# A transformer program on one core: the unread matmuls ahead of the transposes at three block boundaries

## The diff under test

The call of spin ahead of the transposes is taken out of pre_pe. It issued seven matmuls of the identity with a constant, into a bank that the transposes write afterwards without reading it. The one matmul behind the transposes stays, and raw_pe, with its own calls of spin, is as it was.

```diff
     def pre_pe(pe, n):
         pe.wait_ge(g["const"], 48)
-        spin(pe, W[3][:], 7)
         for t in range(NT):
             for half in range(2):
                 pe.wait_ge(n_["hn"], 4 * (n - 1) + 2 * t + half + 1)
```

## What the kernel has to compute

```python
def rms_norm(x, g):
    xf = x.astype(jnp.float32)
    y = xf * lax.rsqrt(jnp.mean(xf * xf, -1, keepdims=True) + EPS)
    return (y * g.astype(jnp.float32)).astype(x.dtype)

    for i in range(DEPTH):                      # DEPTH = 2
        a = rms_norm(h, norm_g[i, 0])
...
        h = h + rms_norm(a, norm_g[i, 1])
        f = conv_ffn(rms_norm(h, norm_g[i, 2]), ffn_w_up[i], ffn_conv_w[i], ffn_conv_b[i], ffn_w_down[i])
        h = h + rms_norm(f, norm_g[i, 3])
    return h
...
def hybrid_layer(x, ...):
    h = rmsnorm(x, pre_norm_w)
...
    return x + rmsnorm(out, post_norm_w)
```

## Where the time went without the edit

| what | before |
|---|---|
| time, median of 3 runs (lowest to highest) | 1062.79 us (1062.23 to 1063.73) |
| the profiled execution: its time, its span | 1062.33 us, 1060.5 us |
| PE busy | 1032.5 us, 97% of the span |
| DVE, ACT, POOL busy | 667.5, 556.7, 415.4 us |
| the chain that ended last, PE's share | 88% |
| granted clock of PE, mean | 0.998 |

### Its profile

The page is one execution under the profiler, slowest core; times in us unless marked ns, Lnnn a source line. Parts: engine busy times, 40 slices in busy tenths (PEclk is TensorE's granted clock), DMA queues, the critical chain, the costliest instruction groups (busy, mean ns, idle before and its releaser), DMA issues.

```text
span 1060.5 us, 21783 instructions
## 1 busy us (share of the span) xinstructions
PE 1032.5 (97%) x8214; PEld 948.2 (89%) x8214; DVE 667.5 (63%) x1101; ACT 556.7 (52%) x1010; POOL 415.4 (39%) x282
## 2 busy tenths in 40 slices
PE   9899999999999999899999999999999999999997
PEld 7799699999988998699999997899999999999996
DVE  4555767677667666776766755766676555554445
ACT  5455665555555554756555565644543355554443
POOL 1000234433352233334333464865654375533331
PEclk9999999999999999999999999999999999999999
DMA  8333465665543444265656524333213244446551
GB/s 326 121 117 129 138 214 187 194 197 177 175 164 121 157 138 140 90 227 181 205 177 208 161 102 151 109 121 106 95 61 120 81 137 151 151 138 217 189 182 46
DMA packets 45992, 161.75 MB, mean 153 GB/s; under 512 B 5232, under 2 KB 5488, under 8 KB 45808
## 3 DMA queue, kind: packets, MB, share of 16 engines
q1 hardware_dynamic: 44784, 156.79, 45.0%
q0 software_dynamic: 1152, 4.19, 1.3%
HBM read 159.91 MB, written 1.05 MB: 152 GB/s over the span
## 4 chain that ended last, share of the span: by engine, by line
PE 88%; DVE 4%; POOL 3%; ACT 2%; issue 1%; DMA 1%; SPq 0%; DVEq 0%; ACTq 0%
PE work L399 14%; PE work L401 13%; PE work L400 13%; PE work L1764 9%; PE acc L399 6%; PE acc L400 6%; PE acc L401 5%; PE work L2486 4%; PE work L2498 3%; PE acc L2498 2%; POOL low L368 1%; PE acc L2015 1%; PE acc L2029 1%; PE acc L2031 1%; PE work L991 1%
## 5 line engine op out<-in xcount | busy, mean ns | idle before, releaser
L368 POOL TENSOR_TENSOR low<-raw,high 128x1024 fp32r<-128x1024 f32 x109 | 264.6, 2431 | 285.1 <-ACT high L357 282.6
L368 DVE TENSOR_TENSOR low<-raw,high 128x1024 fp32r<-128x1024 f32 (+2 forms) x184 | 271.8, 1485 | 159.1 <-ACT high L357 159.0
L357 ACT ACTIVATE high<-raw 128x1024 fp32r<-128x1024 f32 (+2 forms) x293 | 299.6, 1031 | 43.0 <-DMA raw<-in_w_out 26.1
L399 PE MATMUL work<-xh,high 128*128 128x256 f32 (+1 forms) x1032 | 290.1, 281 | 0.8 <-DVE low L368 0.8
L400 PE MATMUL work<-xl,high 128*128 128x256 f32 (+1 forms) x1032 | 288.0, 279 | 0.0
L401 PE MATMUL work<-xh,low 128*128 128x256 f32 (+1 forms) x1032 | 287.9, 279 | 0.0
L399 PEld LDWEIGHTS work<-xh,high 128*128 128x128 f32 (+1 forms) x1032 | 193.3, 187 | 8.1 <-issue 4.9
L400 PEld LDWEIGHTS work<-xl,high 128*128 128x128 f32 (+1 forms) x1032 | 193.4, 187 | 1.7
L401 PEld LDWEIGHTS work<-xh,low 128*128 128x128 f32 (+1 forms) x1032 | 193.3, 187 | 0.2
L1226 POOL TENSOR_TENSOR h<-gelu,cv 128x256 f32<-128x256 f32 x44 | 50.5, 1148 | 198.9 <-ACT gelu L1147 97.4
L1764 PE MATMUL work<-xh,high 128*128 128x256 f32 x256 | 76.7, 299 | 0.0
(11 more groups left out here) (393 smaller groups left out, 2196.1 us busy)
## 6 DMA issues: line engine op xcount, KB each, us to landing
raw<-in_w_ffn SPq DMA_DIRECT2D x132, 512.0 KB, 4.3
raw<-in_w_out SPq DMA_DIRECT2D x39, 512.0 KB, 4.2
raw<-in_w_att SPq DMA_DIRECT2D x32, 512.0 KB, 3.8
raw<-in_w_diff SPq DMA_DIRECT2D x31, 512.0 KB, 4.3
raw<-in_w_gdn SPq DMA_DIRECT2D x24, 512.0 KB, 3.7
raw<-in_w_mla SPq DMA_DIRECT2D x8, 512.0 KB, 3.6
raw<-in_w_gdnz SPq DMA_DIRECT2D x8, 512.0 KB, 3.6
raw<-in_w_mla SPq DMA_DIRECT2D x8, 384.0 KB, 3.1
```

The costliest lines, as they stand in the source:

```text
L357: act.activation(high[k][:, 0:w], raw[k][:, 0:w], ACT.Copy).then_inc(high_done[k], 1)
L368: eng.tensor_tensor(low[k][:, 0:w], raw[k][:, 0:w], high[k][:, 0:w], ALU.subtract).then_inc(low_done[k], 1)
L399: pe.matmul(out, lhs[0], rhs[0], start=start, stop=False)
```

## On the chip

About level: a run takes 0.22% more time than it did.

Without the unread matmuls the kernel takes 1065.44 us (median of 18 runs, 1064.33 to 1066.78) against 1063.19 us before (18 runs): the ratio is 1.0022, with a 95% interval of 1.0016 to 1.0029. It became 2.25 us slower (1.7 to 3.1 us by the interval), in the forecast direction, but by a third of the forecast 6.6 us.

What follows compares the result with a forecast made beforehand. The prediction put each boundary's path on ACT, DVE and POOL, then on PE's transposes and projections at a lowered clock, with PE busy 97% of the span. It summed 1062.8 - 0 + 3 x 2.2 = 1069.4 us, range 1065.6 to 1073.0.

Steps and rivals of the forecast that it cites:

- The removed 6.2 us of work per boundary lie beside the path: At each block handover, the path runs over ACT, DVE and POOL; removing 6.17 us of PE work gives back about nothing.
- The clock is at half speed when the transposes come: At each boundary PE idles 6.3 to 8.0 us, about three times the 2.1 us after which the clock fell to half.
- The price of such a restart: At each boundary, slowed transposes, kept matmul and first projections cost 2.2 us; at program start 4.25 against 2.64 us.
- The range for one boundary, 1.0 to 3.3 us: Span given around the 2.2 us loss expected at each of the three boundaries from the clock restart.
- The strongest way to end not slower: At the boundaries, the clock returns during sparse transposes, whose delay hides in waits: 1062.8 us; chance of the same time 0.12.
- Later stages can't win it back: After the boundaries, PE is busy 97% of the span, so the time lost there is not regained.

## Review

### Why the forecast was right in its direction and too large

The main cause of the 2.25 us is the clock of TensorE. With the unread matmuls gone, PE has no work for 6 to 8 us at each boundary, the granted clock falls from 1.00 to 0.50 (1.2 GHz), and on the path the transposes, the one unread matmul kept behind them and, at two of the boundaries, the first projection matmuls run at that level. By the traces this costs 0.64, 0.98 and 1.55 us at the three boundaries, 3.17 in all. That it is the clock and not the pause is shown within one boundary of a kernel that kept four of the seven matmuls: eight transposes after 2.69 us without work, at a clock of 1.00, took their old 1.44 us, as after no pause; the next eight, after a pause of only 0.54 us but at 0.50, took 1.97 us where they had taken 1.32.

Point by point:

- *The removed 6.2 us of work per boundary lie beside the path and give back nothing.* Right. PE was busy 13.2 us less in the whole program, and no boundary became shorter at its transposes; the way from the last accumulation to the first normalised half took 5.93 us at the first boundary (5.92 before) and 7.67 at the last (7.67).
- *The clock is at half speed when the transposes come.* Right at all three boundaries: the granted clock fell 3.5, 4.2 and 3.6 us after PE's last matmul, ahead of the transposes. The Trainium skill, page "TensorE: Matmul & The Clock Gate", section "What's actually happening", names two settings of the clock gate, 2.4 GHz for a busy array and 1.2 GHz for an idle one; the trace agrees, with 1.00 and 0.50 and means in between only where a window holds a change.
- *The price of such a restart: 1.6 us lost at the program's start, so 2.2 us per boundary, 6.6 us in all.* This is the step that failed, in size. The traces have 1.06 us per boundary in the mean (3.17 / 3), half of it, and the timed runs 0.75 (2.25 / 3). The estimate came from a stretch in which PE had nothing but dense matmuls to do. At a boundary most of the time at half clock (6.8 us at the first) goes to waiting for the first normalised half and to sixteen transposes that wait for DVE between groups anyway; they pass on 0.45 to 0.54 us of delay each time. The forecast had the dense projections at half clock for longer than they were: the clock was back 0.34 us before the first projection matmul at the first boundary, 0.26 us behind its start at the middle, 1.27 us behind it at the last, so that the kept matmul and the first projection matmuls added 0.19, 0.44 and 1.01 us.
- *The range for one boundary, 1.0 to 3.3 us.* Two of the three costs, 0.64 and 0.98 us, lie below its low end. The high end comes into reach only when the clock comes back later: with the matmul behind the transposes removed too, in two runs of eleven the time was 1069 us, and the trace of one of them has the projections at half pace for 4.6 us at the first boundary, a cost of 2.6 us there and of 6.7 us in the three. The forecast took that case for the likely one.
- *The strongest way to end not slower: the clock is granted again during the transposes, and their delay hides in their waits.* Not so. The first boundary came nearest: the clock was back 0.34 us before the first projection matmul, but the slowed transposes had by then passed on 0.45 us.
- *Later stages can't win it back, since PE is busy 97% of the span.* Right by the traces: between the boundaries the two kernels differ by less than 0.1 us per stretch. But the measured 2.25 us are less than the 3.17 of the boundaries, and the forecast had no term for that.

What stays open is this difference of 0.9 us. In the trace before, ACT waits 1.03 us for a weight load ahead of the middle boundary, and in the trace after it doesn't. Of the four traces whose first boundary ran at full clock two have the wait (7.00 us from the last accumulation to the normalised half in the kernel before, 7.16 with only the middle boundary changed, against 5.91 with only the last changed and with an eighth matmul at the first), of the four whose first boundary was slowed by the clock none has it (5.91 to 5.92). That the later start lets the load land in time was argued and not shown: the kernel made to test it, with an eighth unread matmul at the first boundary, didn't move that boundary's end (5.37 us, 5.38 before). Two against none of four may be chance. The timed runs don't settle it either: with one boundary changed their intervals (0.9993 to 1.0011 for the first as for the last, 0.9997 to 1.0015 for the middle) all hold a change of nothing, and the one for the last ends at 1.2 us, below the 1.40 us of its trace. So the three prices rest on the traces, and only their sum on timed runs too.

### What to carry to other kernels

Work whose result nobody reads can pay if it stands in a pause of TensorE ahead of work on the path: look at the granted clock at the end of each pause, not at the busy time that is saved. Price a fall of the clock by the work that is on the path while it lasts: here sixteen transposes, which wait for another engine anyway, passed on about 0.5 us, while dense projection matmuls followed each other at 0.21 us and not 0.12 for as long as the clock was low. Filling half of a pause bought nothing here (a ratio of 1.0022 to the kernel before with four of seven matmuls kept as with none), and the clock still fell, even between two groups of transposes.

### What the runs showed of the hardware

- The time between PE's last dense work and the fall of the clock was not fixed: about 2.1 us at the end of the kernel before, 3.5, 4.2 and 3.6 us at the boundaries of the kernel after, and at that kernel's end the clock was still at 1.00 in the window from 2.5 to 3.5 us behind PE's last matmul.
- The clock can fall between two groups of transposes: with four matmuls kept it was 1.00 during the first eight transposes of the first boundary and 0.50 during the next eight. The last of the four had ended 4.1 us before the first eight were done.
- The price of one fall follows the moment at which the clock comes back, counted from the start of the first normalised half: 0.64 us where it was back 5.06 us behind that start (first boundary, kernel after), 0.93 at 5.65 (first boundary, four kept), 1.09 at 5.96 (middle, four kept), 1.40 at 6.40 (only the last boundary changed), 1.59 at 6.85 (last, four kept), and 2.6 at 10.10 (first, no matmul behind the transposes). How long the clock had been low by then didn't set it: at the first boundary it was low for 3.4 us with four kept and cost 0.93, and for 6.8 us with none kept and cost 0.64.
- That moment changes between executions and kernels, so one boundary has no one price: the first cost 0.64, 0.86 and 0.93 us in three traces, the middle 0.98, 1.09 and 1.53, the last 1.40, 1.55 and 1.59. With only the first boundary changed, six runs had a mean granted clock of 0.995 and took 1061.68 to 1062.55 us, five had 0.993 and took 1063.19 to 1064.71.
